# The residual's input tiles loaded into the places of the residual stream, ten of them during the merge

### Which function is being tuned?

```
def layer(x, ...):
    hn = rmsnorm(x, g_mix)
    z = hn @ w_in                       # 1024 -> 4096; z is cut into u, bg, cg, hv, gp, gc
    pool_out, _ = pool_branch(u, ...)   # 512 wide
    conv_out, _ = conv_branch(bg, cg, hv, ...)
    merged = sigmoid(gp) * (pool_out @ w_pool_up) + sigmoid(gc) * (conv_out @ w_conv_out)
    x = x + merged @ w_o
    hn = rmsnorm(x, g_ffn)
    gu = hn @ w_ffn_in                  # 1024 -> 2 * 2816
    x = x + (silu(gu[..., :D_FF]) * gu[..., D_FF:]) @ w_ffn_out
    x = x + sigmoid(rmsnorm(x, g_ple) @ w_ple_gate) * (p_l @ w_ple)
    return x, ...                       # then rmsnorm(x, g_final)
```

### What does the change do?

x is loaded into the places of `x_res` themselves, and the addition reads and writes the same place. The tiles are laid out in the order `SG`, so that tiles 0 to 9 lie in places 4 to 12 and 16, and tiles 10 to 16 in places 13 to 15 and 0 to 3. Tiles 0 to 9 are loaded in strips 3 to 7 of the merge, two in each, from SyncE's queue; each load is held by a sum of the strip before. Tiles 10 to 16 are loaded together at the end of the merge, also from SyncE's queue, which issues the transposes as well. The four buffers `xin5` are gone. All later uses of `x_res` go through `SG`.

```diff
+    SG = list(range(4, 13)) + [16, 13, 14, 15, 0, 1, 2, 3]
...
-    xin5 = []
-    for i in range(2):
-        t_, o = sbt(o, [128, D], F32)
-        xin5.append(t_)
...
+    Dxr = [em.newsem("dxr%d" % i) for i in range(NT)]
+
+    def xr_load(t, gate=()):
+        em.dma("sp", x_res[:, SG[t], :], xtile(t), Dxr[t], reads=list(gate), writes=[Rx[t]])
+
+    for t in range(10):
+        Rx[t].inherit(*Rwp, *Ru, *Rv, *Rt, Rctm, Rctv, Rwgf, *Rxn1, *Rs4[14:])
     for m in range(2, 8):
+        if m >= 3:
+            xr_load(2 * m - 6, [Rm[m - 1][0]])
+            xr_load(2 * m - 5, [Rm[m - 1][3]])
         sl = s4_slots()
         for tb in range(5):
             s4_unit(m, tb, sl)
         w_done(*sl)
...
-    for t in range(NT):
-        Rx[t].inherit(*alls4)
-    def s5_x(t):
-        if t < NT:
-            em.dma("pool", xin5[t % 4][:, :], xtile(t), Dxin5[t % 4], writes=[Rxin5[t % 4]])
+    for t in range(10, NT):
+        Rx[t].inherit(*(Rs4 + Rwp + Ru + Rv + Rt + Rwf + [Rctm, Rctv, Rwgf] + Rxn1))
 
     def s5_a(t):
...
-        em.op("dve", "tensor_tensor", dict(out=x_res[:, t, :], in0=psum[:, b0:b0 + 2, :].rearrange("p a b -> p (a b)"),
-                                           in1=xin5[t % 4][:, :], op=ALU.add),
-              reads=[Rps[b0], Rps[b0 + 1], Rxin5[t % 4]], writes=[Rx[t]])
-        s5_x(t + 4)
+        em.op("dve", "tensor_tensor", dict(out=x_res[:, SG[t], :], in0=psum[:, b0:b0 + 2, :].rearrange("p a b -> p (a b)"),
+                                           in1=x_res[:, SG[t], :], op=ALU.add),
+              reads=[Rps[b0], Rps[b0 + 1]], writes=[Rx[t]])
 
     w_issue()
     em.dma("sp", gfb[:, :], g_ffn.partition_broadcast(128), Dgfb, writes=[Rgfb])
-    for t in range(4):
-        s5_x(t)
+    for t in range(10, NT):
+        xr_load(t)
```

More of the change, by code:

```diff
@@ L1145, in build_nc @@
         w_done(*sl)
-    Rxin5 = [Res() for _ in range(4)]; Dxin5 = [em.newsem("dxin5%d" % i) for i in range(4)]
     Rxn5 = [Res() for _ in range(4)]
@@ L1151, in build_nc @@
     allpo = [Rpo[k][tb] for k in range(4) for tb in range(5)]
-    for r_ in Rxin5[0:2] + Rxn5:
+    for r_ in Rxn5:
         r_.inherit(*allco)
-    for r_ in Rxin5[2:4] + [Rj5, Rgfb]:
+    for r_ in [Rj5, Rgfb]:
         r_.inherit(*allpo)
-    alls4 = Rs4 + Rwp + Ru + Rv + Rt + Rwf + [Rctm, Rctv, Rwgf] + Rxn1
-    for t in range(NT):
-        Rx[t].inherit(*alls4)
-    def s5_x(t):
-        if t < NT:
-            em.dma("pool", xin5[t % 4][:, :], xtile(t), Dxin5[t % 4], writes=[Rxin5[t % 4]])
+    for t in range(10, NT):
+        Rx[t].inherit(*(Rs4 + Rwp + Ru + Rv + Rt + Rwf + [Rctm, Rctv, Rwgf] + Rxn1))
     def s5_a(t):
@@ L1180, in build_nc @@
             s5_a(k)
-            st5[k] = norm_stat(x_res[:, k, :], Rx[k], junk5, Rj5)
+            st5[k] = norm_stat(x_res[:, SG[k], :], Rx[k], junk5, Rj5)
         if k >= 1:
@@ L1185, in build_nc @@
             em.op("dve", "reciprocal", dict(out=rs, in_=ms), reads=[Rms], writes=[Rrs])
-            em.op("dve", "scalar_tensor_tensor", dict(out=xn5[t % 4][:, :], in0=x_res[:, t, :], scalar=rs, in1=gfb[:, :],
+            em.op("dve", "scalar_tensor_tensor", dict(out=xn5[t % 4][:, :], in0=x_res[:, SG[t], :], scalar=rs, in1=gfb[:, :],
                                                       op0=ALU.mult, op1=ALU.mult),
@@ L1193, in build_nc @@
         for tb in range(5):
-            Ract[fl][tb].inherit(*allpo, Rgfb, Rj5, *Rxin5[2:4])
+            Ract[fl][tb].inherit(*allpo, Rgfb, Rj5)
     Rsg6 = [Res(), Res()]; Rxn6 = [Res() for _ in range(4)]; Rj6 = Res()
     for r_ in Rsg6 + Rxn6 + [Rj6]:
-        r_.inherit(*allco, *Rxin5[0:2], *Rxn5)
+        r_.inherit(*allco, *Rxn5)
     Rwfo = [Res(), Res()]; Dwfo = [em.newsem("dwfoa"), em.newsem("dwfob")]
@@ L1261, in s6_out @@
               lambda k, half, wi=wi: wfo[wi][:, k, half * 512:(half + 1) * 512], [Rwfo[wi]], nf)
-        em.op("dve", "tensor_tensor", dict(out=x_res[:, t, :], in0=psum[:, b0:b0 + 2, :].rearrange("p a b -> p (a b)"),
-                                           in1=x_res[:, t, :], op=ALU.add),
+        em.op("dve", "tensor_tensor", dict(out=x_res[:, SG[t], :], in0=psum[:, b0:b0 + 2, :].rearrange("p a b -> p (a b)"),
+                                           in1=x_res[:, SG[t], :], op=ALU.add),
               reads=[Rps[b0], Rps[b0 + 1]], writes=[Rx[t]])
@@ L1277, in s6_norm_steps @@
                 if 0 <= k - 1 < NT:
-                    st6[k - 1] = norm_stat(x_res[:, k - 1, :], Rx[k - 1], junk6, Rj6)
+                    st6[k - 1] = norm_stat(x_res[:, SG[k - 1], :], Rx[k - 1], junk6, Rj6)
                 t = k - 2
@@ L1282, in s6_norm_steps @@
                     em.op("dve", "reciprocal", dict(out=rs, in_=ms), reads=[Rms], writes=[Rrs])
-                    em.op("pool", "tensor_tensor", dict(out=xn6[t % 4][:, :], in0=x_res[:, t, :], in1=rs.to_broadcast([128, D]), op=ALU.mult),
+                    em.op("pool", "tensor_tensor", dict(out=xn6[t % 4][:, :], in0=x_res[:, SG[t], :], in1=rs.to_broadcast([128, D]), op=ALU.mult),
                           reads=[Rx[t], Rrs], writes=[Rxn6[t % 4]])
@@ L1331, in s7_b @@
         em.op("dve", "tensor_tensor",
-              dict(out=x_res[:, t, cs], in0=x_res[:, t, cs], in1=tt7[i][:, cs], op=ALU.add),
+              dict(out=x_res[:, SG[t], cs], in0=x_res[:, SG[t], cs], in1=tt7[i][:, cs], op=ALU.add),
               reads=[Rtt7[i][h] for h in rr], writes=[Rx[t]] if t != LAST else [Rxl[h0]])
@@ L1341, in s7_c1 @@
         Rms = Res(); Rrs = Res()
-        em.op("act", "activation", dict(out=junk[:, :], in_=x_res[:, t, :], func=AF.Square, scale=1.0 / 32.0, accum_out=ms),
+        em.op("act", "activation", dict(out=junk[:, :], in_=x_res[:, SG[t], :], func=AF.Square, scale=1.0 / 32.0, accum_out=ms),
               reads=[Rx[t]], writes=[Rjunk, Rms])
@@ L1348, in s7_c2 @@
         rs, Rrs = s7rs[t]
-        em.op("dve", "scalar_tensor_tensor", dict(out=x_res[:, t, :], in0=x_res[:, t, :], scalar=rs, in1=gfin[:, :],
+        em.op("dve", "scalar_tensor_tensor", dict(out=x_res[:, SG[t], :], in0=x_res[:, SG[t], :], scalar=rs, in1=gfin[:, :],
                                                   op0=ALU.mult, op1=ALU.mult),
               reads=[Rrs, Rgfin], writes=[Rx[t]])
-        em.dma("sp", ytile(t), x_res[:, t, :], Dyo[t % 8], reads=[Rx[t]], final=True)
+        em.dma("sp", ytile(t), x_res[:, SG[t], :], Dyo[t % 8], reads=[Rx[t]], final=True)
     for k in range(NT):
@@ L1372, in last_sq @@
         cs = slice(h * 512, (h + 1) * 512)
-        em.op("act", "activation", dict(out=junk[:, cs], in_=x_res[:, LAST, cs], func=AF.Square, scale=1.0 / 32.0, accum_out=msl[h]),
+        em.op("act", "activation", dict(out=junk[:, cs], in_=x_res[:, SG[LAST], cs], func=AF.Square, scale=1.0 / 32.0, accum_out=msl[h]),
               reads=[Rxl[h]], writes=[Rjunk, Rml[h]])
@@ L1390, in build_nc @@
         cs = slice(h * 512, (h + 1) * 512)
-        em.op("dve", "scalar_tensor_tensor", dict(out=x_res[:, LAST, cs], in0=x_res[:, LAST, cs], scalar=rsl, in1=gfin[:, cs],
+        em.op("dve", "scalar_tensor_tensor", dict(out=x_res[:, SG[LAST], cs], in0=x_res[:, SG[LAST], cs], scalar=rsl, in1=gfin[:, cs],
                                                   op0=ALU.mult, op1=ALU.mult),
               reads=[Rrs, Rgfin, Rml[h]], writes=[Rxl[h]])
-        em.dma("sp" if h == 0 else "act", ytile(LAST)[:, cs], x_res[:, LAST, cs], Dyo[(LAST + 3 * h) % 8], reads=[Rxl[h]], final=True)
+        em.dma("sp" if h == 0 else "act", ytile(LAST)[:, cs], x_res[:, SG[LAST], cs], Dyo[(LAST + 3 * h) % 8], reads=[Rxl[h]], final=True)
     assert wst["taken"] == len(WL) and wst["issued"] == len(WL), wst
```

### What did one profiled run look like?

One profiled execution on the slowest core, in us unless ns is written; L12 is line 12 of the kernel. 1 busy time (PEld: TensorE's weight loads), 2 busy tenths in 40 slices (PEclk: granted clock), 3 DMA queues, 4 the chain that ended last, 5 costly groups with the idle time before them and its releaser, 6 DMA issues.

```text
span 971.7 us, 14997 instructions; the slowest of 8 cores (964.0 to 971.7 us)
## 1 busy us (share of the span) xinstructions
PE 938.4 (97%) x4984; PEld 455.9 (47%) x4984; DVE 451.6 (46%) x558; ACT 271.3 (28%) x548; POOL 256.6 (26%) x294
## 2 busy tenths in 40 slices
PE   7799899999999989999999999999999999998995
PEld 5544446544544434444444444444444444443442
DVE  3479844322222258527228215422721451264986
ACT  4563634322222134310110110111011001165543
POOL 1046462433344411010110110012111530067342
PEclk9899999999999999999999999999999999999997
DMA  8935661185222599462331442063944420045333
GB/s 260 297 115 132 105 64 19 26 115 54 28 29 28 63 224 273 101 77 22 45 41 13 66 44 22 1 87 32 154 57 53 54 45 0 1 69 123 130 131 131
DMA packets 138892, 80.93 MB, mean 83 GB/s; under 512 B 118895, under 2 KB 121583, under 8 KB 138800
## 3 DMA queue, kind: packets, MB, share of 16 engines
q0 software_dynamic: 77312, 38.35, 28.9%
q1 hardware_dynamic: 61360, 41.36, 16.4%
q10 hardware_dynamic: 144, 0.26, 0.1%
HBM read 87.71 MB, written 9.50 MB: 100 GB/s over the span
## 4 chain that ended last, share of the span: by engine, by line
PE 86%; DMA 4%; DVE 4%; issue 3%; POOL 1%; ACT 1%; DVEq 0%; POOLq 0%; SPq 0%; ACTq 0%
PE psum L90 86%; DVE t L90 4%; DMA t<-xp 3%; ACT t L90 1%; POOL t L90 1%; DMA t<-t 0%; POOL t L118 0%; DVEq L101 0%; DVEq L140 0%; POOLq L140 0%; SPq L118 0%; ACTq L101 0%; POOLq L101 0%; POOLq L117 0%; ACT L90 0%
## 5 line engine op out<-in xcount | busy, mean ns | idle before, releaser
L90 PE MATMUL psum<-t,t 128*128 128x512 bf16 (+2 forms) x4856 | 929.1, 354 | 19.3 <-DVE t L90 14.5
L90 PEld LDWEIGHTS psum<-t,t 128*128 128x128 bf16 x4856 | 446.7, 99 | 501.3 <-issue 28.7
L90 DVE TENSOR_TENSOR t<-psum,t 128x1024 f32<-128x1024 f32 (+5 forms) x375 | 315.8, 845 | 469.3 <-PE psum L90 424.4
L90 ACT ACTIVATE t<-psum 128x512 f32<-128x512 f32 (+6 forms) x288 | 149.7, 533 | 576.6 <-PE psum L90 573.8
L90 POOL TENSOR_TENSOR t<-t,t 128x1 f32<-128x1 f32 (+4 forms) x93 | 113.4, 1227 | 234.2 <-DVE t L90 176.3
L118 POOL DMA_DIRECT2D t<-w_ffn_in x44 | 38.8, 890 | 339.8 <-PE psum L90 339.5
L90 ACT ACTIVATE t<-t 128x1024 bf16<-128x1024 f32 (+6 forms) x160 | 97.3, 619 | 79.8 <-DVE t L90 60.3
L90 DVE SCALAR_TENSOR_TENSOR t<-t,t,t 128x512 f32<-128x512 f32 (+3 forms) x84 | 93.0, 1116 | 21.3 <-POOL t L90 8.5
L90 POOL TENSOR_TENSOR t<-t 128x526 f32<-128x526 f32 (+10 forms) x51 | 54.6, 1072 | 89.2 <-ACT t L90 84.1
L90 DVE TENSOR_TENSOR t<-t,t 128x1024 f32<-128x1024 f32 (+3 forms) x20 | 22.8, 1142 | 2.1
L90 ACT ACTIVATE t<-t,t 128x512 f32<-128x512 f32 (+2 forms) x21 | 14.0, 679 | 23.8 <-DVE t L90 23.8
(11 more groups left out here) (15 smaller groups left out, 20.0 us busy)
## 6 DMA issues: line engine op xcount, KB each, us to landing
t<-w_ffn_in POOLq DMA_DIRECT2D x44, 256.0 KB, 5.4
t<-xp SPq DMA_DIRECT2D x16, 512.0 KB, 14.9
t<-w_in SPq DMA_DIRECT2D x16, 512.0 KB, 16.3
t<-xp POOLq DMA_DIRECT2D x16, 512.0 KB, 5.5
yp<-t SPq DMA_DIRECT2D x16, 512.0 KB, 2.7
t<-w_in POOLq DMA_DIRECT2D x16, 256.0 KB, 6.8
t<-w_ffn_out POOLq DMA_DIRECT2D x4, 1024.0 KB, 10.4
t<-w_o POOLq DMA_DIRECT2D x1, 2048.0 KB, 17.0
```

What stands on the lines that cost most here:

```text
L90: fn = (lambda eng, meth=meth, kw=kw: getattr(eng, meth)(**kw))
```

### How fast was the old version?

| what | value |
|---|---|
| time, median of 3 runs | 974.52 us (973.55 to 980.46) |
| profiled execution: its time | 973.22 us |
| its span on the slowest core, core 7 | 971.7 us |
| spans of cores 0 to 6 | 969.0, 966.6, 968.2, 966.1, 970.5, 967.9, 964.0 us |
| TensorE busy, core 7 | 938.4 us (97%) |
| VectorE, ScalarE, GpSimd busy, core 7 | 451.6, 271.3, 256.6 us |
| chain that ended last: TensorE, DMA, VectorE | 86%, 4%, 4% |
| mean granted TensorE clock of core 7 | 0.988 |
| 16 loads of x in the output projection, 512 KB each, core 7 | issued 337.9 to 381.2 us, 6.4 us to landing (median) |

### What was predicted before the run?

The prediction took TensorE to bound the kernel, with one hole early in the projection (4.2 us on core 7). Taking off 4 us and some scatter among the cores gave 970.2 us, range 968.0 to 973.6 us.

### What happened to the run time?

Faster: a run takes 0.51% less time than it did.

The kernel after takes 968.58 us (median of 7 runs, 966.83 to 970.02), the kernel before 973.87 us (median of 7, 970.72 to 980.46). The ratio is 0.9949, with a 95% interval of 0.9927 to 0.9971: faster by 5.3 us, about half a per cent. The profiled execution took 970.02 us; its slowest core is now core 3 with a span of 968.3 us, and core 7, the slowest of before, has 962.4 us. Now and then the cores of one die, or of both, run at a lower granted clock and the execution takes some per cent longer; such executions are left out of every time given here.

A forecast was written before the change was run, and what follows sets the result against it.

The forecast's parts named there:

- The hole and its price: Early output projection, core 7: 20 missing matmuls, 4.2 us, of which 2.5 us idle and the rest lower clock.
- The ten tiles are in place before the projection begins: Start of the projection: with ten tiles of x loaded, the first addition follows its matmuls at once, removing 4.2 us on core 7.
- Nothing downstream takes the gain back: After 349.79 us the chain is TensorE's own work for 70 us, so the gain should stay.
- The sum: Whole kernel: 4 us taken off, with some scatter among the cores, giving 970.2 us.
- The slowest core: It sets the time: core 7 less 4.2 us (967.5 us) is about level with core 0 less its share.
- The added transfers in the merge find room: Merge: the added loads fit, as the DMA share is 0.23 between 260 and 290 us.
- The way to slower: Merge's end: seven loads (13 us) ahead of SyncE's transposes could delay the fifth scaling, costing about 4 us or more: 975 us.

### Why was the prediction right, and where its reason was too narrow?

**The main cause.** The kernel became faster by 5.3 us (973.87 to 968.58 us) because the first tiles of x no longer come late. Before, they were asked for in GpSimd's queue behind three loads of weights. On core 7 the first landed at 347.98 us, 12.7 us after the merge's end, when TensorE had filled the four pairs of PSUM banks and had stopped at 347.32 us. This pause of TensorE early in the output projection is called the hole from here on. Taking the loads of x off that queue is enough: moved to SyncE's queue, one word and nothing else, they gave 968.93 us (ratio to the kernel before 0.9955, 0.9936 to 0.9975), the whole gain, and no core had the hole. With the ten loads in the merge left out and the rest of the change kept it was 969.15 us. So the loads in the merge and the places in the residual stream aren't needed for the gain. Whether the ten early loads would have been enough by themselves, from GpSimd's queue, wasn't run.

**The hole and its price: right.** The prediction put the loss on core 7 at 4.2 us: 2.5 us in which TensorE stood still, the rest from a granted clock of 0.83 behind it. Measured between two issues of weights that enclose the projection, core 7 took 76.06 us before and 71.72 us after, 4.34 us less; VectorE's wait of 14.7 us for x there is gone. Core 4 lost 3.9 us (3.8 was forecast), the average core 2.1 us, core 6 nothing. With tiles 0 to 3 loaded late again, and tiles 10 to 16 from GpSimd's queue, for which nothing waited, VectorE waited 13.8 us for x on core 3, and the time went back to 972.25 us.

**"The ten tiles are in place before the projection begins": true, but more than needed.** The prediction took this for the reason. A tile need not be there at the start: TensorE has some 14 us before its banks are full (four pairs at 3.45 us, the distance of two additions in the kernel after), and with the queue alone changed the first addition came 6 us after the first load's issue (332.13 to 338.06 us on core 3), and TensorE never stopped. What the prediction didn't weigh was which queue the loads leave.

**Asking sooner isn't enough on the old queue.** With the four loads of x put ahead of the weights in GpSimd's queue the first addition was early as well, yet the kernel was slower than before: 979.84 us, ratio 1.0043 (1.0011 to 1.0076). On core 3, its slowest, the next tiles stood behind the weights (11.9 us to land), transposes took 14.2 us (median), VectorE waited 22.2 us for them and TensorE 7.5 us for VectorE. Loading into the places from that queue, again ahead of the weights, had a hole of the same kind (975.81 us, one execution). With the queue alone changed a tile landed in 5.8 us and a transpose in 5.3 us, while the weights on GpSimd's took 16.2 us without harm. On every core the first four transposes took 9 to 26 us in this order, with the weights still under way, 6 to 10 us with the queue alone changed, with the weights under way too, and 3 to 7 us in the kernel before, where they begin 7 us or more after the weights have landed. So they are slowest where x and weights are both under way on GpSimd's queue. Why that is so, and why on core 3 they stayed slow long after the weights had landed, stays open.

The Trainium skill says in DMA: Bandwidth & Descriptors, section "Issuing engine by pattern", that simple loads and stores belong on SyncE; this case agrees, with a ratio of 0.9955 by that alone. The same page's section "Queues, rings and completion order" says that a DMA engine takes the queues with work in turn. The 5.8 and 16.2 us show two queues under way side by side; no run here shows how the engines divide their time between them.

**Nothing downstream takes the gain back: right, and a little was added.** The sum had 4 us, the medians show 5.3 us (2.8 to 7.1 by the interval). From the first FFN strip to the end the mean core took 559.8 us before and 558.3 us after. Of this 0.4 us is a shorter pause before the last stage (2.74 to 2.33 us, on every core); the clock behind this pause fell on 7 of 8 cores before and on 5 of 8 after. The prediction had no term for it. The pause goes with the places: in all five kernels that have them it is 2.30 to 2.37 us, on either queue; with the four buffers it is 2.71 to 2.78 us from GpSimd's queue and 2.43 to 2.48 us from SyncE's. How places and queue act on it isn't shown.

**The slowest core: another one than forecast.** The prediction subtracted from core 7. In the profile of after core 3 ended last: its merge ended 4.0 us later than the mean core's, and it had waited 3.7 us for `w_pool_up` at 107 us, ahead of any load that the change moves. Some cores of before wait there too (up to 2.7 us). Allowing for scatter among the cores was right.

**The added transfers in the merge find room: right.** On core 7 the DMA share there rose from 0.23 to 0.41, with no pause of TensorE.

**The way to slower: real, and nearer than it looked.** The prediction feared the seven loads at the merge's end ahead of the transposes, and reckoned that they take 13 us. In the kernel after they took 16.5 us on core 3, with the three loads of weights under way beside them (first issue at 339.09 us, last landing 12.8 us after its issue at 342.79 us). The first transpose landed 11.5 us after its issue at 347.36 us, and the fifth scaling, which needs it, began at 359.81 us: about a microsecond to spare. On core 1 there was nothing to spare, and VectorE waited 0.2 us for the transpose. Here are the two landings and the fifth scaling on core 3, then the wait on core 1:

```profile
t<-xs SPq DMA_DIRECT2D x1, 512.0 KB, 12.8
t<-t SPq DMA_TRANSPOSE x1, 11.5
...
359.81 1.28 DVE L90 SCALAR_TENSOR_TENSOR t<-t,t,t 128x1024 bf16<-128x1024 f32 x1 [0.17 <-DVE t L90]
```

```profile
DVE t L90 <- DMA t<-t: 0.2, 1, 0.2
```

With all 17 loads there, on core 3 VectorE waited 17.3 us for that transpose and TensorE 7.6 us for VectorE, and the kernel took 979.01 us (one execution). The hole of that kernel was 9.4 us on average.

### What carries over to other kernels?

When an engine's first input of a stage is late, look at what stands ahead of it in the queue that issues it: here it paid to put the loads that were needed now and the bulk loads that were needed later on different queues, and merely putting the urgent ones first in the shared queue did not pay. Before building early loads and a new layout, try the cheapest cut, the queue alone. And count what goes ahead of small transfers that share the queue: 7 loads of 512 KB passed here with a microsecond to spare or none, 17 cost 8 to 11 us on every core.

### What did the runs show of the hardware that was not expected?

- A stage without a pause is the same on all cores to 0.01 us (71.72 or 71.73 us in three kernels, 24 cores, from the first load of weights at the merge's end to the next that TensorE lets go), so one profile of eight cores tells a hole of a few tenths that the times don't resolve.
- DMA transposes of one tile took 2.8 us (median) with little beside them, 5.2 to 5.4 us beside loads of x on their own queue and 5.0 to 5.4 us beside loads of x on GpSimd's behind the weights (cores 1, 3 and 7). With x ahead of the weights on GpSimd's queue the median was 6.0, 14.2 and 6.3 us on the same cores, and the first four took 9 to 26 us on every core.
- 256 KB of weights took 5.3 to 8.1 us to land (medians of three loads on cores 1, 3 and 7) when they were first in GpSimd's queue with x behind them; beside x on SyncE's they took 16 us with the queue alone changed and 19 to 20 us in the kernel after (cores 1 and 3).
- After nearly the same pause before the last stage the granted clock fell to its lower level, 1.2 GHz, on some cores and not on others: 7 of 8 with 2.71 to 2.78 us, 5 of 8 with 2.30 to 2.35 us in the kernel after, 2 of 8 with 2.43 to 2.48 us in the kernel with the queue alone changed.
